# A hybrid attention layer on one core: the denominators of a tile are worked out behind another of the next tile's maxima

**Profile.** The page is one execution under the profiler, slowest core; times in us unless marked ns, Lnnn a source line. Parts: engine busy times, 40 slices in busy tenths (PEclk is TensorE's granted clock), DMA queues, the critical chain, the costliest instruction groups (busy, mean ns, idle before and its releaser), DMA issues.

```text
span 1668.6 us, 25622 instructions
## 1 busy us (share of the span) xinstructions
PE 1629.1 (98%) x8476; PEld 1460.1 (88%) x8476; DVE 1018.3 (61%) x1613; ACT 873.2 (52%) x1827; POOL 765.5 (46%) x807
## 2 busy tenths in 40 slices
PE   4999999999999999999989999999999999999999
PEld 2888999999999999999968888888888888889999
DVE  4553666663343344333389988888888888745442
ACT  4664666640010100100279989989889898823320
POOL 0002898960000000000079999999999999800000
PEclk8999999999999999999979999999999999999999
DMA  9662323342131231124152223113211211265441
GB/s 366 221 206 101 120 101 110 112 145 84 58 108 54 71 107 53 59 68 121 40 132 87 84 51 93 38 35 85 64 31 35 65 31 50 76 211 182 177 158 49
DMA packets 127232, 168.47 MB, mean 101 GB/s; under 512 B 10816, under 2 KB 113728, under 8 KB 126272
## 3 DMA queue, kind: packets, MB, share of 16 engines
q1 hardware_dynamic: 122032, 163.19, 30.3%
q10 hardware_dynamic: 5136, 4.46, 0.8%
HBM read 117.54 MB, written 50.07 MB: 100 GB/s over the span
## 4 chain that ended last, share of the span: by engine, by line
PE 85%; DMA 4%; DVE 3%; ACT 3%; SPq 2%; issue 2%; POOL 1%; DVEq 0%; POOLq 0%; ACTq 0%
PE ps L808 39%; PE ps L926 14%; PE ps L989 13%; PE ps L1087 11%; PE ps L981 7%; DMA scr<-in_xtok 1%; DMA raw<-in_w_in 1%; DMA xt<-in_xtok 1%; DVE stt L1856 1%; DMA out_y<-yo 1%; ACT scr L1175 1%; SPq L535 1%; PE ps L860 0%; PE ps L861 0%; SPq L430 0%
## 5 line engine op out<-in xcount | busy, mean ns | idle before, releaser
L808 PE MATMUL ps<-hT,w 128*128 128x448 f32 (+1 forms) x3360 | 677.3, 361 | 0.3 <-DVE w L1500 0.3
L808 PEld LDWEIGHTS ps<-hT,w 128*128 128x128 f32 x3360 | 621.7, 188 | 48.2 <-DVE w L1500 1.1
L926 PE MATMUL ps<-kb,qb 128*128 (+2 forms) x1276 | 321.3, 381 | 8.5 <-ACT e L1376 4.0
L1856 DVE TENSOR_REDUCE stt<-ps 128x1 f32<-128x1024 f32 x252 | 273.6, 1086 | 58.8 <-PE ps L926 58.4
L1376 ACT ACTIVATE e<-ps,stt 128x1024 f32<-128x1024 f32 x252 | 255.6, 1014 | 61.1 <-DVE stt L1856 54.6
L989 PE MATMUL ps<-at,vb 128*128 128x256 f32 x1088 | 276.7, 381 | 0.8 <-ACT atto L1320 0.5
L758 POOL TENSOR_TENSOR stt<-stt,lamc 128x2 f32<-128x2 f32 x64 | 12.5, 195 | 505.8 <-DVE stt L1882 505.8
L926 PEld LDWEIGHTS ps<-kb,qb 128*128 128x128 f32 x1276 | 217.8, 192 | 26.5 <-issue 7.1
L989 PEld LDWEIGHTS ps<-at,vb 128*128 128x128 f32 x1088 | 199.0, 190 | 29.0 <-ACT atto L1320 3.2
L764 POOL TENSOR_TENSOR e<-e,stt 128x384 f32<-128x384 f32 x192 | 212.5, 1107 | 5.0
L1282 ACT ACTIVATE scr<-ps 128x448 f32<-128x448 f32 (+1 forms) x40 | 20.9, 532 | 311.5 <-PE ps L808 311.5
(11 more groups left out here) (161 smaller groups left out, 1751.8 us busy)
## 6 DMA issues: line engine op xcount, KB each, us to landing
raw<-in_w_in SPq DMA_DIRECT2D x32, 512.0 KB, 4.4
qb<-spill_q SPq DMA_DIRECT2D x256, 64.0 KB, 2.3
scr<-in_xT SPq DMA_DIRECT2D x8, 1024.0 KB, 6.1
raw<-in_w_gate SPq DMA_DIRECT2D x16, 512.0 KB, 4.4
spill_k<-scr SPq DMA_DIRECT2D x32, 224.0 KB, 2.2
spill_q<-scr SPq DMA_DIRECT2D x32, 224.0 KB, 2.2
mixc<-spill_cv SPq DMA_DIRECT2D x8, 896.0 KB, 7.9
xr<-in_xT SPq DMA_DIRECT2D x4, 1792.0 KB, 13.2
```

Source lines behind the costliest of these rows:

```text
L808: mm = pe.matmul(out, slot_of(l, j), rhs_of(r, j), start=(i == 0 and j == 0), stop=(i == 2 and j == DJ - 1))
L926: mm = pe.matmul(out[:, c0 - k0:c1 - k0], qb[:, t, ver, m], keys, start=(ver == 0), stop=(ver == 1))
L1856: dve.tensor_reduce(stt[:, b, 0, 3 * m + c:3 * m + c + 1], pair(c), AX.X, ALU.max, negate=True).then_inc(mx_done, 1)
```

**Timings so far.**

- median of 3 runs: 1669.56 us (1669.47 to 1671.62)
- the profiled execution, its time: 1670.42 us
- the profiled execution, its span: 1668.6 us
- mean granted TensorE clock: 0.992
- TensorE (PE) busy: 1629.1 us (98%)
- VectorE (DVE) busy: 1018.3 us (61%)
- ScalarE (ACT) busy: 873.2 us (52%)
- GpSimd (POOL) busy: 765.5 us (46%)

**Reference program.**

```python
def _diff_attention(q, k, v, lam):
    ...
    scale = HEAD_DIM ** -0.5

    def one(qblk):
        s = jnp.einsum('bqhmd,bkhmd->bhmqk', qblk, k).astype(jnp.float32) * scale
        p = jax.nn.softmax(s, axis=-1)
        a = p[:, :, 0] - lam * p[:, :, 1]
        return jnp.einsum('bhqk,bkhe->bqhe', a.astype(v.dtype), v)
    ...
```

**Modification.** In a step that has scores (`sc`), VectorE's three operations on the denominators of the tile before are issued in part 1, behind the step's second maximum and the maximum of the third piece of map 0, and ahead of the weight split L1815 where the step has one. Before, they were issued in part 0, behind the first maximum and the copy of a transposed block (L1823). In the step without scores that closes the loop they stay in part 0.

```diff
                     if p == 0 and tr_last:
                         tr_dve(n - 1 - S_TR, (t - 1 - S_TR) % 4)
-                    if p == 0 and den:
+                    if p == (1 if sc else 0) and den:
                         dve.wait_ge(f_done, n)
                         dve.tensor_tensor(stt[:, 1 - b, 4, :], stt[:, 1 - b, 3, :], stt[:, 1 - b, 1, :], ALU.mult)\
                             .then_inc(fz_done, 1)
-                    if p == 0 and den:
+                    if p == (1 if sc else 0) and den:
                         dve.wait_ge(fz_done, n)
                         dve.tensor_reduce(stt[:, 1 - b, 5, 0:2], three(stt[:, 1 - b, 4, :]), AX.X, ALU.add)\
                             .then_inc(den_done, 1)
-                    if p == 0 and den:
+                    if p == (1 if sc else 0) and den:
                         dve.wait_ge(den_done, n)
                         dve.reciprocal(stt[:, 1 - b, 6, 0:2], stt[:, 1 - b, 5, 0:2]).then_inc(rden_done, 1)
```

**Forecast.** The prediction took TensorE to set the span where the change acts. From 1669.6 us it added 3 us for the split tiles and took off 1 us for the earlier maxima: 1671.6 us, range 1666.0 to 1679.0.

**After the run.** Run time stayed within half a per cent, up by 0.14%.

| | before | after |
|---|---|---|
| median | 1670.07 us (20 runs) | 1672.80 us (20 runs, 1670.65 to 1676.21) |
| ratio to before | | 1.0014, 95% interval 1.0008 to 1.0020 |
| span of the profiled execution | 1668.6 us | 1669.7 us |

The change makes the kernel slower by 0.14%: small, but clear of the noise of these runs. The two profiled executions differ by 1.1 us.

The account below looks back on a forecast made before the run.

Parts of the forecast that it names:

- The main loop keeps TensorE full: 0 us.: Main loop: TensorE, busy 30.00 of 30 us, stays full despite the later denominators, so the change costs 0 us.
- The factors come 1.43 us later in the main loop and fit into 1.82 us to spare.: Main loop: denominators come 1.43 us later, behind two maxima; GpSimd's factors had 1.82 us to spare before ScalarE took them.
- Behind the split, the factors come late, 0.8 us a step, and half of it reaches TensorE, 3 us.: Eight weight-split tiles: coefficients 2.64 us later against 1.82 to spare, 0.8 late; half reaches TensorE, 8 x 0.4 = 3 us.
- The earlier maxima give back about 1 us in the first tiles.: First tiles: the two maxima start earlier and give back about 1 us of the waits there.
- The rival, a gain of 0.4 us in each of thirteen tiles: First tiles: earlier second maximum frees TensorE, split costs nothing, 1664.5 us; faster by over 0.2% had chance 0.16.

**Why the prediction was right in size and wrong in its reasons.**

**The time.** Forecast were 1671.6 us, 2 us more than before, in a range of 1666.0 to 1679.0; measured were 1672.80 against 1670.07 us, ratio 1.0014 (1.0008 to 1.0020). The size and the sign came out as forecast. The reasons behind them hold in part.

**The main cause.** In the eight steps that carry a split of the output weights, GpSimd is what sets the pace. Its round from tile to tile took 81.89 us for eight tiles before and 83.46 us after. The 1.57 us of difference come from idle time: with the denominators in the early place, VectorE's multiply for them (L1874) got in between GpSimd's two additions (L773) in every other step, so that the denominators were ready before GpSimd had ended. In the late place it comes during the second addition, is held until that ends, and GpSimd then stands idle 0.5 us in every step: 4.0 us in eight rounds, where it was 2.0 us before; its other time fell by 0.4 us. A round of after is 9.94 us of GpSimd's operations with their hold-ups and 0.5 us of idle time, and that is the whole step of 10.43 us. Three runs bear that out. With the late place everywhere but in the split steps, the multiply fell between the additions each time, that idle time was gone, the split steps took 9.84 to 9.90 us, and the kernel 1667.13 us, 0.9978 of before. With half of one addition left out, the steps fell to 10.08 us with the late place and from 10.19 to 9.73 us with the early one. With the split moved to the end of the step they stayed at 10.5 us.

**"The main loop keeps TensorE full: 0 us."** The 0 us are right: 46 steps took 438.72 us before and 438.78 after. The reason is not. The forecast read TensorE's 30.00 busy of 30 us as the limit. With GpSimd's addition shortened, the same 46 steps took 436.69 us, in either place: GpSimd's round had set 9.54 us a step. At 9.49 us it no longer does, since it idles 0.85 to 1.29 us a step; that TensorE is the limit there is likely, and not shown. The step has the same length in both kernels because in both the multiply waits there for the end of both additions (before 0.69 us, to 1199.92, where the additions end at 1199.90; after 0.42 us, to 1212.17, where they end at 1212.15), and the idle 0.5 us follows it in either place. The Trainium skill says in "Perfetto Trace Analysis" (Identifying the Most-Contended Engine) that matmul busy time is a poor measure of the distance to the limit, since matmuls are pipelined. The trace agrees: busy showed 30.00 of 30 us before and also in the kernel with the shortened addition that runs 0.05 us a step faster.

**"The factors come 1.43 us later in the main loop and fit into 1.82 us to spare."** Nearly: the factors came at 1213.12, and ScalarE took them at 1213.16 after 0.20 us of waiting. The multiply took 0.42 us there, 0.26 more than alone, since GpSimd held it up. The wait did not lengthen the step.

**"Behind the split, the factors come late, 0.8 us a step, and half of it reaches TensorE, 3 us."** This is the step that failed. The first half is what happened: GpSimd's first multiply took 1.10 us where it had taken 0.2, and ScalarE waited 0.80 us in these steps. But with the split at the end of the step the multiply was back at 0.20 us and the steps were no shorter, 10.51 to 10.53 us; the kernel took 1674.2 us, 1.0012 of before. What the split takes from GpSimd, 0.9 to 1.1 us, it takes wherever it stands; before, it took it from a multiply of 384 columns (1.91 us where its like took 0.8), and that was missed as a cost that already existed. The eight steps took 1.93 us more, of which GpSimd's rounds, by their idle time and not by this path, make up 1.57; that the term of 3 us lies near it is chance. The path may still have a price, though. With the shortened addition, where GpSimd no longer sets the late place's step, these steps took 2.86 us more with the late place than with the early one, and the late factors are a likely reason.

**"The earlier maxima give back about 1 us in the first tiles."** Not shown. The first four steps are 0.41 us shorter in after, and 0.97 us with the late place outside the split steps. But they were also 0.73 us shorter in the kernel that has the late place in the split steps alone, and that kernel runs these four in the old order. The rival, a gain of 0.4 us in each of thirteen tiles (written as 1664.5 us; its own numbers give 1669.6 - 5.2 = 1664.4), did not come with the change as made. A gain of 0.22% came once the split steps were left in their old order; 2.68 us of it lie in these eight steps, where GpSimd's idle time was gone, and not in an earlier maximum.

**What stays open.** With the late place in the split steps alone, the kernel was not told apart from before (1.0006, 0.9997 to 1.0015). The effects do not add up, likely because the place in one stretch decides where GpSimd stands at the start of the next; that was not tried by itself. Why the kernel before falls into the two cases in turn was not tried. The cause above is shown for the 1.57 us of the eight rounds in one profiled execution of each kernel. The profiled executions differ by 1.1 us and the medians by 2.7 us; the runs after the change spread over 5.6 us against 3.2 us before, and no trace shows where the rest falls. The last step grew from 8.12 to 8.98 us, unexplained. The other limit of the split steps, at about 10.1 us, was met and not named.

**What to carry to other kernels.**

Where two engines exclude each other, follow the round of each engine from one tile to the next, work, hold-ups and idle time together, and compare that length with the pace of the loop; a full TensorE in the page doesn't rule such a round out. A tiny operation on VectorE that takes 0.4 or 1.3 us where its like takes 0.16, and ends with a GpSimd operation, marks the place where the round closes; here, whether it started just ahead of the last long GpSimd operation or just inside it decided whether the 0.5 us behind it were hidden. A new order can be right in one stage and wrong in the next: make the change stage by stage and measure each.

**What the runs showed of the hardware.**

- A VectorE operation with both inputs in SBUF (stt, e and wo in the rows) and a GpSimd one held each other up for the rest of the other's length, however small: a multiply of 6 elements a partition took 1.35 us (0.16 alone) and one of 2 elements on GpSimd 1.10 us (0.20 alone). VectorE's maxima from PSUM (ps in the rows, 0.96 us), the small sum L1878 (0.16 us) and the reciprocal (0.17 us) ran beside a GpSimd addition at their usual length. The Trainium skill has the rule in "SBUF — State Buffer" (Who interferes with whom): a VectorE instruction with two SBUF inputs contends with a GpSimd instruction that reads SBUF, the ports that they share are an exclusive lock, and on Trainium2 a `tensor_reduce` never contends. The trace agrees with it in these rows.
- Two GpSimd additions in a row let VectorE's waiting multiply in between them: it ended 0.03 us behind the first one's end, at 928.07 us, and the pair took 2.78 us where the pair undisturbed took 2.79 us. So the gap between two GpSimd operations let VectorE in at no visible cost; no run here cuts a long operation in two.
- From the end of the reciprocal to GpSimd's start lay 0.07 to 0.08 us. Its 0.49 us of idle time are the sum (0.16 us) and the reciprocal (0.17 us) on VectorE, behind the end of the multiply, and the time between these operations.
